# The WKV input stage of a hybrid SSD / RWKV-7 step, with its eight pairs of heads ordered as a pipeline of two pairs

### Which function is being tuned?

```
xx = (rw + p['mu_shift'] * (shifted - rw)).astype(f32)
...
w_logit = p['w0'][:, None, None, :] + jnp.einsum('dblr,drc->dblc', jnp.tanh(jnp.stack([wlf, wlb])), p['w2'])
decay = jnp.exp(-jnp.exp(-jax.nn.softplus(-w_logit.astype(f32)) - 0.5))
a = jax.nn.sigmoid(p['a0'][:, None, None, :] + jnp.einsum('dblr,drc->dblc', jnp.stack([alf, alb]), p['a2']))
kk = to_heads(k * p['k_k'])
kk = kk * lax.rsqrt(jnp.sum(kk * kk, axis=-1, keepdims=True) + 1e-12)
k_dir = k[None] * (1 + (a - 1) * p['k_a'])
y, s = wkv7_scan(both(rh), to_heads(per_dir(decay)), to_heads(per_dir(k_dir)), both(vh), both(kk), ...)
...
bonus = jnp.sum(rh * k_mean * p['r_k'], axis=-1, keepdims=True) * vh
```

### Which lines change?

The loop of each engine runs over n from -1, and one turn has parts of pairs n, n + 1 and n + 2. On DVE the scans of pair n + 1 come ahead of the products of pair n. On ACT the logarithm and root of pair n + 1 come ahead of its three exponentials (before, behind them), and the sigmoids of pair n + 2 end the turn. On PE the projection of v and the norm's product of pair n + 1 stand ahead of the r projection, the logits and the k projection of pair n + 2. POOL takes its subtraction for pair n + 1 ahead of the product `kk_a` of pair n. The store of v has a semaphore of its own, and weights are loaded three pairs ahead. The arithmetic and the tiles stay as they are. The diff, cut (POOL's loop, the stores, the semaphore lists and the waits in `take` and `scans` are left out):

```diff
-    for n in range(PAIRS):
-        SEQUENCE += [(n, "norm"), (n, "bonus")]
-        SEQUENCE += [(n + 1, x) for x in LOGITS] if n + 1 < PAIRS else []
+    for n in range(-1, PAIRS):
+        SEQUENCE += [(n, "bonus")] if n >= 0 else []
+        SEQUENCE += [(n + 1, "norm")] if n + 1 < PAIRS else []
+        SEQUENCE += [(n + 2, x) for x in LOGITS] if n + 2 < PAIRS else []
...
-            proj(0, 0)
-            logits(0)
-            for x in (1, 2):
-                proj(0, x)
-            for n in range(PAIRS):
-                ahead = n + 1 < PAIRS
-                if ahead:
-                    proj(n + 1, 0)
+            def norm(n):
                 free(n, "norm")
                 pe.wait_ge(sq_done, n + 1)
                 pe.matmul(bank(n, "norm"), g.head_ones, inv[:, :], start=True, stop=True).then_inc(b_full, 1)
-                if ahead:
-                    proj(n + 1, 1)
+
+            def sum_bonus(n):
                 free(n, "bonus")
                 pe.wait_ge(rk_done, n + 1)
                 pe.matmul(bank(n, "bonus")[:, 0:OWN], g.head_ones, kds[:, :], start=True, stop=True).then_inc(b_full, 1)
-                if ahead:
-                    logits(n + 1)
+
+            proj(0, 0)
+            logits(0)
+            proj(0, 1)
+            for n in range(-1, PAIRS):
+                if n >= 0:
+                    sum_bonus(n)
+                if n + 1 < PAIRS:
                     proj(n + 1, 2)
+                    norm(n + 1)
+                if n + 2 < PAIRS:
+                    proj(n + 2, 0)
+                    logits(n + 2)
+                    proj(n + 2, 1)
...
-                if ahead:
-                    take(n + 1, 0)
+            def inverse(n):
                 act.wait_ge(b_full, use(n, "norm") + 1)
                 act.activation(inv[:, :], bank(n, "norm"), ACT.Ln, bias=tiny[:, 0:1]).then_inc(inv_chain, 1)
                 act.wait_ge(inv_chain, n + 1)
                 act.activation(inv[:, :], inv[:, :], ACT.Exp, scale=-0.5).then_inc(root_done, 1)
-                if ahead:
-                    take(n + 1, 1)
-                    if n + 2 < PAIRS:
-                        round_up(n + 2, 1)
-                    gates(n + 1)
-                    take(n + 1, 2)
-                    if n + 2 < PAIRS:
-                        round_up(n + 2, 2)
+
+            def decays(n):
+                s = n % 2
+                act.wait_ge(before, n + 1)
+                if n >= 2:
+                    act.wait_ge(carried, n - 1)
+                    act.wait_ge(rhat, 2 * (n - 1))
+                act.activation(gg[:, s, :], cum[:, s, :], ACT.Exp, scale=-LOG_DECAY).then_inc(g_done, 1)
+                act.activation(dec[:, s, :], dec[:, s, :], ACT.Exp, scale=-LOG_DECAY).then_inc(gbef_done, 1)
+                act.activation(cum[:, s, :], cum[:, s, :], ACT.Exp, scale=LOG_DECAY).then_inc(ginv_done, 1)
+
+            for x in (1, 2):
+                round_up(0, x)
+            for x in (0, 1):
+                take(0, x)
+            gates(0)
+            act.wait_ge(tiny_set, 1)
+            for n in range(-1, PAIRS - 1):
+                if n + 2 < PAIRS:
+                    round_up(n + 2, 1)
+                act.wait_ge(a_done, 3 * (n + 1) + 2)
+                if n >= 0:
+                    act.wait_ge(kk_done, 2 * n + 2)
+                act.activation(inv[:, :], k_[:, (n + 1) % 2, :], ACT.Square, scale=g.v("k_k")[:, n + 1:n + 2]).then_inc(sq_done, 1)
+                take(n + 1, 2)
+                inverse(n + 1)
+                decays(n + 1)
+                if n + 2 < PAIRS:
+                    take(n + 2, 0)
+                    round_up(n + 2, 2)
+                    take(n + 2, 1)
+                    gates(n + 2)
...
+            def inputs(n):
                 s = n % 2
-                r, k, v = r_[:, s, :], k_[:, s, :], v_[:, s, :]
-                if n + 1 < PAIRS:
-                    low_part(n + 1, 2)
-                dve.wait_ge(kds_done, n + 1)
-                dve.scalar_tensor_tensor(out=kds[:, :], in0=r, scalar=g.v("r_k")[:, n:n + 1], in1=kds[:, :],
-                                         op0=ALU.mult, op1=ALU.mult).then_inc(rk_done, 1)
                 dve.wait_ge(root_done, n + 1)
                 if n >= 1:
                     dve.wait_ge(kk_a, n)
+                    dve.wait_ge(ahat, n)
...
-
-                ends = gg[:, s, :].rearrange("p (c t) -> p c t", t=WC)
-                dve.wait_ge(g_done, n + 1)
-                dve.tensor_tensor(carry[:, n, :], ends[:, :, 0], ends[:, :, WC - 1], ALU.min).then_inc(carried, 1)
                 dve.wait_ge(kk_done, 2 * n + 2)
                 dve.scalar_tensor_tensor(out=hat[:, s, A_HAT, :], in0=kk[:, :], scalar=-1.0, in1=dec[:, s, :],
                                          op0=ALU.mult, op1=ALU.mult).then_inc(ahat, 1)
+
+            def outputs(n):
+                s = n % 2
                 dve.wait_ge(kk_a, n + 1)
                 dve.tensor_tensor(hat[:, s, B_HAT, :], rate[:, s, :], cum[:, s, :], ALU.mult).then_inc(bhat, 1)
+                dve.wait_ge(a_done, 3 * n + 3)
+                dve.wait_ge(b_full, use(n, "bonus") + 1)
+                dve.scalar_tensor_tensor(out=bonus[:, n, :], in0=bank(n, "bonus")[:, 0:OWN], scalar=0.5, in1=v_[:, s, 0:OWN],
+                                         op0=ALU.mult, op1=ALU.mult).then_inc(bonus_done, 1)
+
+            def weigh(n):
+                dve.wait_ge(kds_done, n + 1)
+                dve.scalar_tensor_tensor(out=kds[:, :], in0=r_[:, n % 2, :], scalar=g.v("r_k")[:, n:n + 1], in1=kds[:, :],
+                                         op0=ALU.mult, op1=ALU.mult).then_inc(rk_done, 1)
+
+            for x in (1, 2):
+                low_part(0, x)
+            for x in (0, 1):
+                mix(0, x)
+            for n in range(-1, PAIRS):
+                if n >= 0:
+                    ends = gg[:, n % 2, :].rearrange("p (c t) -> p c t", t=WC)
+                    dve.wait_ge(g_done, n + 1)
+                    dve.tensor_tensor(carry[:, n, :], ends[:, :, 0], ends[:, :, WC - 1], ALU.min).then_inc(carried, 1)
                 if n + 1 < PAIRS:
-                    mix(n + 1, 0)
-                dve.wait_ge(b_full, use(n, "bonus") + 1)
-                dve.scalar_tensor_tensor(out=bonus[:, n, :], in0=bank(n, "bonus")[:, 0:OWN], scalar=0.5, in1=v[:, 0:OWN],
-                                         op0=ALU.mult, op1=ALU.mult).then_inc(bonus_done, 1)
+                    scans(n + 1)
+                if n + 2 < PAIRS:
+                    low_part(n + 2, 1)
+                if n >= 0:
+                    inputs(n)
                 if n + 1 < PAIRS:
-                    mix(n + 1, 1)
-                    scans(n + 1)
-                    if n + 2 < PAIRS:
-                        low_part(n + 2, 1)
                     mix(n + 1, 2)
+                if n >= 0:
+                    outputs(n)
+                if n + 2 < PAIRS:
+                    low_part(n + 2, 2)
+                if n + 1 < PAIRS:
+                    weigh(n + 1)
+                if n + 2 < PAIRS:
+                    mix(n + 2, 0)
+                    mix(n + 2, 1)
```

More of the change, by code:

```diff
@@ L1149, in phase_rwkv_in @@
     bonus_done, carried = sem("rw_bonus_done"), sem("rw_carried")
-    chan_out = [sem("rw_chan_out0"), sem("rw_chan_out1")]
-    CHAN_STORES = 5
+    chan_out, val_out = ([sem(f"rw_{n}_out{s}") for s in (0, 1)] for n in ("chan", "val"))
+    CHAN_STORES = 4
     PARTS = 3
@@ L1186, in load, with store_val @@
                 pair_w.load(sp, n)
+            def store_val(n):
+                half, j = n // (PAIRS // 2), n % (PAIRS // 2)
+                sp.wait_ge(a_done, 3 * n + 3)
+                sp.dma_start(stored.val[:, half, :, j, :].rearrange("u p t -> p u t"), tiles_of(v_[:, n % 2, :]))\
+                  .then_inc(val_out[n % 2], 16)
             def store_chan(n):
@@ L1190, in store_chan @@
                 half, j = n // (PAIRS // 2), n % (PAIRS // 2)
-                sp.wait_ge(a_done, 3 * n + 3)
-                sp.dma_start(stored.val[:, half, :, j, :].rearrange("u p t -> p u t"), tiles_of(v_[:, s, :])).then_inc(chan_out[s], 16)
+                sp.wait_ge(rhat, 2 * n + 2)
+                sp.dma_start(stored.chan_r[:, half, :, j, :].rearrange("d p t -> p d t"), r_hat[:, s, :, :]).then_inc(chan_out[s], 16)
                 for q, made in ((K_HAT, khat), (A_HAT, ahat), (B_HAT, bhat)):
@@ L1196, in store_chan @@
                       .then_inc(chan_out[s], 16)
-                sp.wait_ge(rhat, 2 * n + 2)
-                sp.dma_start(stored.chan_r[:, half, :, j, :].rearrange("d p t -> p d t"), r_hat[:, s, :, :]).then_inc(chan_out[s], 16)
+            load(2)
+            store_val(0)
             for n in range(PAIRS):
-                if n + 2 < PAIRS:
-                    load(n + 2)
+                if n + 3 < PAIRS:
+                    load(n + 3)
                 store_chan(n)
+                if n + 1 < PAIRS:
+                    store_val(n + 1)
             for s in (0, 1):
```

(48 more changed lines are left out.)

### What did one profiled run look like?

The page is one execution under the profiler, slowest core; times in us unless marked ns, Lnnn a source line. Parts: engine busy times, 40 slices in busy tenths (PEclk is TensorE's granted clock), DMA queues, the critical chain, the costliest instruction groups (busy, mean ns, idle before and its releaser), DMA issues. The chain is left out here.

```text
span 1084.9 us, 17432 instructions; the slowest of 8 cores (1063.0 to 1084.9 us)
## 1 busy us (share of the span) xinstructions
PE 831.9 (77%) x7173; PEld 589.7 (54%) x7173; DVE 617.7 (57%) x924; ACT 370.1 (34%) x560; POOL 259.3 (24%) x321
## 2 busy tenths in 40 slices
PE   5859999888688579989850848598588775758996
PEld 2437777763344347766640423464448775327884
DVE  0547888622488864878860388543006343218986
ACT  1054333112342126877760000121221211137774
POOL 0161111001356422353441039300008310000000
PEclk9879999959788889999975869799799896888998
DMA  9522222173854142554427958547441322978980
GB/s 270 195 97 79 80 95 78 39 242 101 232 211 156 63 161 73 175 168 138 131 67 258 278 174 292 178 127 254 165 118 50 90 85 80 339 294 268 330 352 19
DMA packets 86815, 179.17 MB, mean 165 GB/s; under 512 B 35664, under 2 KB 57488, under 8 KB 77776
## 3 DMA queue, kind: packets, MB, share of 16 engines
q1 hardware_dynamic: 85008, 152.89, 44.3%
q10 hardware_dynamic: 1728, 25.17, 6.2%
HBM read 159.92 MB, written 18.12 MB: 164 GB/s over the span
## 5 line engine op out<-in xcount | busy, mean ns | idle before, releaser
L293 PE MATMUL ada_ps<-ada_w,ada_wide 128*128 128x512 f32 x128 | 63.5, 656 | 25.4 <-DMA ada_w<-in_w_ada 25.4
L213 DVE TENSOR_TENSOR ff_w_lo<-fu_raw,ff_w_hi 128x2048 fp32r<-128x2048 f32 x33 | 75.4, 2292 | 11.0 <-ACT ff_w_hi L209 11.0
L136 PE MATMUL cv_ps<-h_hi,cv_w_hi 128*128 128x512 f32 x160 | 65.5, 409 | 13.1 <-POOL h_lo L428 11.8
L209 ACT ACTIVATE ff_w_hi<-fu_raw 128x2048 fp32r<-128x2048 f32 x33 | 63.2, 1917 | 17.1 <-PE ff_pu L2229 11.9
L586 DVE SCALAR_TENSOR_TENSOR cv_acc<-cv_pad,vec,cv_acc 128x512 f32<-128x512 f32 (+1 forms) x96 | 65.7, 684 | 4.0 <-POOL cv_pad L492 1.1
L136 PE MATMUL cv_ps<-h_lo,cv_w_hi 128*128 128x512 f32 x160 | 63.4, 396 | 0.0
L136 PE MATMUL cv_ps<-h_hi,cv_w_lo 128*128 128x512 f32 x160 | 63.2, 395 | 0.0
L136 PE MATMUL rw_pa<-h_hi,rw_w_hi 128*128 128x512 f32 x128 | 53.9, 421 | 8.3 <-DVE rw_w_lo L1387 8.3
L293 PEld LDWEIGHTS ada_ps<-ada_w,ada_wide 128*128 128x128 f32 x128 | 26.7, 213 | 58.7 <-issue 54.6
L1747 PE MATMUL wk_ps<-wk_ab 64*64 64x64 f32 x640 | 16.8, 275 | 51.0 <-DMA wk_ab<-scratch_chan 35.2
L136 PE MATMUL rw_pa<-h_hi,rw_w_lo 128*128 128x512 f32 x128 | 52.3, 408 | 0.0
(11 more groups left out here) (372 smaller groups left out, 2090.5 us busy)
## 6 DMA issues: line engine op xcount, KB each, us to landing
fu_raw<-in_w_gu SPq DMA_DIRECT2D x22, 1024.0 KB, 11.3
ada_w<-in_w_ada SPq DMA_DIRECT2D x8, 2048.0 KB, 14.1
wk_ring<-in_w_m ACTq DMA_DIRECT2D x8, 2048.0 KB, 10.9
rw_w<-in_w_rkv SPq DMA_DIRECT2D x8, 1664.0 KB, 8.0
cv_w_raw<-in_w_xbc SPq DMA_DIRECT2D x24, 512.0 KB, 3.5
fu_raw<-in_w_down SPq DMA_DIRECT2D x11, 1024.0 KB, 10.3
dt_z_w<-in_w_z SPq DMA_DIRECT2D x4, 2048.0 KB, 14.6
wk_ring<-in_w_ada ACTq DMA_DIRECT2D x4, 2048.0 KB, 12.8
```

The lines of the kernel that those rows point to most:

```text
L136: last = pe.matmul(out, a[:, k, :], b[:, k, :], start=(k == 0 and n == 0), stop=(k == KD - 1 and n == len(terms) - 1))
L209: act.activation(hi[:, u % self.SLOTS_HI, :], self.raw[:, u % self.SLOTS_RAW, :], ACT.Copy).then_inc(self.high, 1)
L213: dve.tensor_tensor(lo[:, u % self.SLOTS_HI, :], self.raw[:, u % self.SLOTS_RAW, :], hi[:, u % self.SLOTS_HI, :].bitcast(F32), ALU.subtrac ...
L293: last = pe.matmul(self.ps[:, n % self.banks, :], self.wide[:, k, :], wt[:, k, :], start=(k == 0), stop=(k == KD - 1))
```

### How fast was the old version?

| quantity | value |
|---|---|
| time, median of 3 runs | 1090.39 us (1081.5 to 1097.85) |
| the profiled execution | 1086.73 us, its span 1084.9 us |
| busy over the span | PE 77%, DVE 57%, ACT 34%, POOL 24% |
| PE, 500 to 520 us | 17.96 us busy, granted clock 0.91 |
| mean of one Square of 512 (L1316) | 710 ns |
| the two passes of the norm's product (L1249) | 1.10 us |
| the logits' products (L1232, L1235), start of the first to start of what follows | 508.78 to 510.87 us |
| mean of one `take` of k (L1270) | 675 ns |
| the two kk products (L1430) | 1.01 us |

### Faster or slower?

Change in run time: +4.0%.

The changed kernel takes 1129.14 us (median of 4 runs, 1121.78 to 1136.92), the kernel before in the same comparison 1088.41 us. The ratio is 1.0404, with a 95% interval of 1.0319 to 1.0489. (A few executions in which one die ran at a visibly lower clock are left out of every time and ratio here.)

The account below looks back on a forecast made before the run. The prediction took a new loop through PE, ACT and DVE in the WKV input stage to set the turn: +14 us over six turns, about +6 in front, about -2 behind, sum +18, giving 1108 us, between 1096 and 1119.

Parts of the forecast that it names:

- a new loop through kk, square, norm's product, k projection, gates and scans: WKV input stage: steps one after the other take 21.9 us a turn, with handovers 22.5, against 20.1 before.
- The saved table load: ACT in the WKV input stage: one of four table loads a turn, 1.28 us, is removed.
- The way to the other side: WKV input stage: more overlap lets DVE set 16.5 us turns, saving 25 us, for 1065; faster by over 2% given 0.08.
- the sum, +18 us: Whole kernel: longer turns, later first scans and a small saving after the last scans add 18 us, for 1108 us.
- six steady turns: WKV input stage: each turn grows by 2.4 us, from 20.1 to 22.5, over six turns 14 us.
- in front of them: Stage start: first scans wait for the k projection, the second for a whole loop, adding about 6 us.
- behind the last scans: Stage end: about 2 us saved, since the logarithm no longer stands behind the exponentials.
- The new turn: WKV input stage after the change: 21.9 us of steps in sequence, estimated at 22.5 us with handovers.
- The old turn: WKV input stage before the change: 141 us over seven turns, 20.1 us each, set by a loop through all engines.

### Why was the prediction wrong in size, and where?

**The main cause.** The new order makes the steady turn of the stage (from the scans of one pair to those of the next, without the first turn) 25.4 us instead of 19.3, because two buffers with one slot too few each close a loop through PE, ACT and DVE: the SBUF tile inv (the square of pair n + 1 waits for kk of pair n, which stands behind scans that need the gates, which need the k projection, which stands behind the norm's product of that very square), and the PSUM bank of the bonus (the logits of the core's own tokens of pair n + 2 wait for it, and it is read late in DVE's turn). With a second slot for inv alone the kernel took 1123.1 us (1.039 of the kernel before in the same comparison) and 25.8 us a turn, with the bonus read early alone 1126.3 us (1.0325) and 25.6, with both 1084.5 us (0.9963) and 18.5; the changed kernel takes 1129.1 us (1.0404) and 25.4.

**Right:** that a new loop through kk, square, norm's product, k projection, gates and scans sets the turn and not the busiest engine, and that the kernel gets slower. The trace of the changed kernel shows this loop link by link, and in it PE waits 7.1 us a turn for the square. The saved table load seems to have brought nothing, since ACT then waits 4.2 to 5.6 us for the k projection anyway; this is read from the trace, and no run tests it. The way to the other side, DVE alone at 16.5 us a turn, did not come: the overlap that it needed is what the two loops forbid, and even with both open the turn is 18.5 us.

**Incomplete:** the loop was taken for the only one. The one through the bonus bank is nearly as long: in the changed kernel the bank is free only 0.8 to 2.7 us before it is wanted. It added nothing to the change's own time, but it is why a second slot for inv alone was no cure: with that slot PE stood 6.6 us a turn waiting for the bonus instead, and the k projection behind that wait ran partly at the low clock.

**The step that failed: the sum, +18 us against about +41.** All three of its terms were mis-sized, the length of the turn most of all. On core 4, whose span grew by 37.6 us, they came out as follows; measured, they add up to +37.0.

| term | forecast | measured on core 4 |
|---|---|---|
| six steady turns | 6 x (22.5 - 20.1) = +14 | 6 x (25.41 - 19.30) = +36.7 |
| in front of them | +6 | second scans at 438.23 in place of 439.19: -1.0 |
| behind the last scans | -2 | 13.4 us to the last b_hat in place of 12.1: +1.3 |

- The new turn was 2.9 us too short. Its terms were lengths from the old trace, where PE hardly rested and GpSimd stood still during kk. In the new loop PE has been idle for 7 us when the norm's product starts, and the products behind it run at the low clock: norm's product and r projection, put at 1.1 + 1.95 = 3.05 us, took 4.1 to 5.3, 4.7 in the mean of the six turns. And the kk products took 2.28 us instead of 1.0, since they now fall under GpSimd's subtraction. That is 1.65 + 1.28 = 2.9 us. Two runs bear it out, each from the changed kernel: with the v projection made twice, which keeps PE busy, it did norm and r projection in 2.7 us and the turn was 1.5 us shorter; with the two GpSimd products swapped the kk products took 1.00 us and the turn was 1.6 us shorter.
- The old turn was taken 0.8 us too long. 20.1 us was the mean of seven turns, but the first lasts 25.2 (413.97 to 439.19), the other six 19.3.
- For the same reason the +6 us in front was counted twice and came out as -1.0: the first scans do start 7 us later (421.06 in place of 413.97), but the long first turn of before already held that wait, and the second scans start within 1 us of each other.
- Behind the last scans nothing was saved. VectorE now makes the products of two pairs there, from 594.30 us on, and gets to kk of the last pair only at 603.02, 9.3 us after the last step of the scans; before it had one pair left, and kk came 8.3 us after that step.

That the slow products follow PE's idle time fits what the Trainium skill says in "TensorE: Matmul & The Clock Gate", section "What's actually happening": the clock is throttled by default and activity releases it. This trace agrees: granted 0.50 (1.2 GHz) from 498.4 to 501.8 us, in the r projection behind a wait of 7.15 us, and 1.00 (2.4 GHz) from 504.1 to 509.5 us. Core 4, changed kernel:

```profile
498.40:501.80 3.40, 3.40 (x17) 3.39 (x16) 3.29 (x15) 3.12 (x4) 2.04 (x3) 0.50 0.36 99
504.10:509.50 5.40, 5.40 (x25) 4.46 (x25) 1.87 (x4) 0.27 (x1) 0.00 (x0) 1.00 0.83 182
```

### What carries over to other kernels?

Before a stage is reordered into a deeper pipeline, write down for each single-slot tile and each PSUM slot who frees it and who wants it next, and add up the work between in each engine's new program order; the longest such ring, not the busiest engine, is the turn, and rings of nearly the same length must be opened together, since opening one can show nothing, as here (25.8 and 25.6 us a turn alone, 18.5 together). Price the ring with the clock and the neighbours that the new order gives: here the r projection behind an idle TensorE took up to 3.4 us instead of 1.8, and VectorE products that now fall under GpSimd's took 2.28 instead of 1.00 and 2.15 instead of 0.81. Take the old turn from steady turns, without the first.

### What did the runs show of the hardware?

In this case a VectorE product with two SBUF inputs that starts while GpSimd works ends only some 0.7 us after GpSimd is done. In the changed kernel the a_hat product starts at 496.27 us and takes 2.15 us, 0.81 when alone; GpSimd's product ran from 495.69 to 497.74, and 497.74 + 0.68 is the 498.42 at which a_hat ends. The k_hat product, which started at 495.54, 0.15 us ahead of GpSimd's, took its usual 0.81. Core 4, changed kernel, DVE and then POOL:

```profile
495.54 0.81 DVE L1448 TENSOR_TENSOR rw_hat<-last_state,rw_cum 128x640 f32<-128x640 f32 x1
496.27 2.15 DVE L1450 SCALAR_TENSOR_TENSOR rw_hat<-y_tok,rw_dec 128x640 f32<-128x640 f32 x1
```

```profile
495.69 2.05 POOL L1367 TENSOR_TENSOR rw_rate<-rw_rate,y_tok 128x640 f32<-128x640 f32 x1 [0.89 <-DVE y_tok L1442]
```

The Trainium skill, "SBUF — State Buffer", section "SBUF: two separate sides", calls the port pair of the two engines an exclusive lock that whoever starts first keeps for the whole instruction. Both halves of that agree with these rows.

More work can shorten a turn: 24 superfluous products a pair, put where TensorE stood idle, raised its granted clock in the stage from 0.83 to 1.00 and took 1.5 us off a 25.4 us turn. The kernel's time did not show it (1.038 of the kernel before, against 1.0404).
